# Gated queries and keys: from one float32 pass to three passes of heads and rests

**Trace summary.** How to read it: one execution, slowest core, us unless ns; L and a number is a source line. 1 busy time by engine, 2 the same in 40 slices (tenths; PEclk the granted TensorE clock), 3 DMA queues, 4 the chain that set the end, 5 groups by cost and what they waited for, 6 DMA issues and landing times.

```text
span 1510.7 us, 20256 instructions
## 1 busy us (share of the span) xinstructions
PE 1425.4 (94%) x6710; PEld 1037.1 (69%) x6710; DVE 1155.0 (76%) x1658; ACT 908.5 (60%) x1346; POOL 549.6 (36%) x240
## 2 busy tenths in 40 slices
PE   7999999998899999999799999999989899999996
PEld 4787465567577887777556864654766778887773
DVE  5797897333579999999758968963425899999996
ACT  5743355743557878788475533458235588778881
POOL 2432332060005655554542414311400166655544
PEclk9999999999989999999999999999999899999998
DMA  7342610413149999999651421105040599999994
GB/s 230 92 99 55 221 48 9 168 29 113 55 141 337 400 399 399 399 399 399 222 195 43 112 88 65 57 1 197 1 167 1 187 373 399 398 398 398 398 401 187
DMA packets 151483, 312.72 MB, mean 207 GB/s; under 512 B 33158, under 2 KB 46380, under 8 KB 151228
## 3 DMA queue, kind: packets, MB, share of 16 engines
q1 hardware_dynamic: 140300, 271.39, 49.7%
q0 software_dynamic: 6624, 24.12, 4.2%
q10 hardware_dynamic: 4496, 16.40, 2.7%
HBM read 287.76 MB, written 29.50 MB: 210 GB/s over the span
## 4 chain that ended last, share of the span: by engine, by line
PE 48%; DVE 23%; DMA 16%; issue 6%; ACT 6%; DVEq 1%; POOL 0%; SPq 0%; ACTq 0%; POOLq 0%
PE ps L709 13%; DMA arena<-in_w_down 10%; PE ps L727 7%; DVE rest_w_down L1434 7%; PE ps L1511 5%; DMA arena<-in_w_gate 4%; DVE rest_w_up L1434 3%; DVE rest_w_gate L1434 3%; PE ps L1533 3%; DVE xg_rest L1447 2%; PE ps L816 2%; PE ps L1627 2%; PE ps L730 2%; ACT head_w_down L1429 2%; PE ps L1646 1%
## 5 line engine op out<-in xcount | busy, mean ns | idle before, releaser
L2097 POOL TENSOR_TENSOR rest_w_down<-arena,head_w_down 128x2048 fp32r<-128x2048 f32 x30 | 188.9, 6296 | 194.5 <-ACT head_w_down L1429 194.5
L1434 DVE TENSOR_TENSOR rest_w_down<-arena,head_w_down 128x2048 fp32r<-128x2048 f32 x30 | 150.0, 5002 | 15.2 <-ACT head_w_down L1429 15.2
L1434 DVE TENSOR_TENSOR rest_w_gate<-arena,head_w_gate 128x2048 fp32r<-128x2048 f32 x64 | 145.8, 2279 | 0.1
L1434 DVE TENSOR_TENSOR rest_w_up<-arena,head_w_up 128x2048 fp32r<-128x2048 f32 x64 | 143.4, 2280 | 0.1
L1429 ACT ACTIVATE head_w_gate<-arena 128x2048 fp32r<-128x2048 f32 x60 | 114.8, 1919 | 41.4 <-DMA arena<-in_w_gate 41.4
L1429 ACT ACTIVATE head_w_down<-arena 128x2048 fp32r<-128x2048 f32 x60 | 115.2, 1926 | 37.8 <-DMA arena<-in_w_down 37.3
L1429 ACT ACTIVATE head_w_up<-arena 128x2048 fp32r<-128x2048 f32 x64 | 122.0, 1945 | 8.6 <-DMA arena<-in_w_up 8.6
L727 PE MATMUL ps<-hT,arena 128*128 128x512 f32 x224 | 107.7, 620 | 3.3 <-ACT arena L949 3.2
L1418 PE MATMUL ps<-head_w_gate,xg_head 128*128 128x512 f32 x256 | 104.3, 408 | 4.5 <-DVE xg_rest L1447 3.6
L1408 PE MATMUL ps<-head_w_down,he_head 128*128 128x512 f32 x240 | 99.6, 415 | 6.9 <-DVE rest_w_down L1434 4.4
L1420 PE MATMUL ps<-head_w_gate,xg_rest 128*128 128x512 f32 x256 | 100.2, 391 | 0.0
(11 more groups left out here) (380 smaller groups left out, 3514.2 us busy)
## 6 DMA issues: line engine op xcount, KB each, us to landing
arena<-in_w_gate SPq DMA_DIRECT2D x64, 1024.0 KB, 10.4
arena<-in_w_up SPq DMA_DIRECT2D x64, 1024.0 KB, 11.3
arena<-in_w_down SPq DMA_DIRECT2D x64, 1024.0 KB, 10.5
arena<-in_w_in SPq DMA_DIRECT2D x10, 1536.0 KB, 6.8
yrows<-yb ACTq DMA_DIRECT2D x30, 512.0 KB, 6.3
arena<-in_w_in SPq DMA_DIRECT2D x4, 2048.0 KB, 8.6
x<-in_x SPq DMA_DIRECT2D x8, 512.0 KB, 13.6
arena<-in_w_in SPq DMA_DIRECT2D x16, 256.0 KB, 4.7
```

Source lines behind the costliest of these rows:

```text
L1434: nc.vector.tensor_tensor(wl[q][:, c, :], raw[q][:, c, :], wh[q][:, c, :].bitcast(F32), ALU.subtract).then_inc(s_split[q], 1)
L2097: nc.gpsimd.tensor_tensor(wl[2][:, c, :], raw[2][:, c, :], wh[2][:, c, :].bitcast(F32), ALU.subtract)\
```

**Old kernel.**

| what | us |
|---|---|
| median of 3 runs (lowest to highest) | 1521.34 (1517.69 to 1522.93) |
| the profiled execution, its own time | 1513.06 |
| its span in the trace | 1510.7 |
| TensorE (PE) busy | 1425.4 (94%) |
| VectorE (DVE) busy | 1155.0 (76%) |
| ScalarE (ACT) busy | 908.5 (60%) |
| GpSimd (POOL) busy | 549.6 (36%) |

**Computes.**

```python
h = rms_norm(x, norm_mix[l])
z = h @ w_in[l]
(g_q, g_k, g_v, g_lr, g_r, d_q, d_k, d_v, i_q, i_k, i_w, c_u) = jnp.split(z, split_at, axis=-1)
log_a = jax.nn.log_sigmoid((g_lr @ gla_wa2[l] + gla_ba[l]).astype(jnp.float32)) / GLA_TAU
o_gla = gla_chunked(g_q.reshape(...), g_k.reshape(...), g_v.reshape(...), log_a.reshape(...))
...
o_dsa = dsa_attention(dq, dk, d_v.reshape(...), i_q.reshape(...), i_k, i_w * (IDX_HEADS ** -0.5), rel_bias, topk)
o_conv = conformer_conv(c_u, conv_w[l], conv_b[l], conv_ln_g[l], conv_ln_b[l])
mix = jnp.concatenate([o_gla..., o_dsa..., o_conv], axis=-1)
x = x + mix @ w_out[l]
```

**Modification.** Chunk 6 (`GATED_CHUNK`) is now multiplied in three passes as well. Its heads are made in eight pieces of two blocks by ScalarE in steps 0, 1, 4 and 5, and its rests by GpSimd in its loop's turns 2, 3, 6 and 7. The heads of `gq` lie in the place of `sq` and `rs`, those of `gk` in the place of `mixg`; the three passes read `hT_head` (in the place of `x`) and `hT_rest` (which overlaps `AT`) until `gk` is done. So three waits move from the end of `cg` to the products of `gk`: the reload of `x`, the first differences on VectorE, and GpSimd's clearing of `AT`. The assumed length of a part of `gq` and `gk` goes from 0.87 to 0.7.

```diff
+        gated_head = [nc.alloc_sbuf_tensor_at(f"gated_head{i}", [P, KD, 256], F32R, offset=at)
+                      for i, at in enumerate((place_of_sel + 4 * NT * S, place_of_mixg))]
...
-            LENGTH = dict(ca=0.7, cg=0.7, gq=0.87, gk=0.87, gr=0.87, gv=0.65, kt=0.6, upd=0.7, o=1.5)
+            LENGTH = dict(ca=0.7, cg=0.7, gq=0.7, gk=0.7, gr=0.87, gv=0.65, kt=0.6, upd=0.7, o=1.5)
...
+            GATED_CHUNK, PIECE = 6, 2
+            def gated_piece(name, c):
+                return (KD // PIECE) * (name == "gk") + c // PIECE
+            def gated_pieces_of(n):
+                return {0: (0, 1), 1: (2, 3), 4: (4, 5), 5: (6, 7)}.get(n, ())
...
@@ sync
-                sp.wait_ge(sN["proj_done"], done("cg"))
+                sp.wait_ge(sN["proj_done"], done("gk"))
                 for t in range(NT):
...
@@ tensor, split_project
+                        if chunk == GATED_CHUNK:
+                            pe.wait_ge(sN["gated_heads"], gated_piece(name, c) + 1)
+                            pe.wait_ge(sN["gated_rests"], gated_piece(name, c) + 1)
                         if kind == "T":
                             o, at = ps[n % 2][0:width, :], slice(col, col + width)
-                            pairs = ((wh[:, c, at], hT_head[:, c, :]), (wl[:, c, at], hT_head[:, c, :]), (wh[:, c, at], hT_rest[:, c, :]))
+                            hat = slice(col % 256, col % 256 + width) if chunk == GATED_CHUNK else at
+                            pairs = ((wh[:, c, hat], hT_head[:, c, :]), (wl[:, c, at], hT_head[:, c, :]), (wh[:, c, hat], hT_rest[:, c, :]))
...
@@ scalar
+                def gated_heads(piece):
+                    kind, rows, at = gated_at(piece)
+                    if piece == 0:
+                        act.wait_ge(s_w[k_of(GATED_CHUNK)], chunks_loaded(GATED_CHUNK))
+                    if piece == KD // PIECE:
+                        act.wait_ge(sN["proj_done"], done("cg"))
+                    nc.scalar.activation(gated_head[kind][:, rows, :], chunk_at(GATED_CHUNK)[:, rows, at], ACT.Copy)\
+                      .then_inc(sN["gated_heads"], 1)
...
                     turned(n)
+                    for piece in gated_pieces_of(n):
+                        gated_heads(piece)
...
@@ vector, differences
                     if v == 0:
-                        dve.wait_ge(sN["proj_out"], done("cg"))
+                        dve.wait_ge(sN["proj_done"], done("gk"))
...
@@ gpsimd, in the loop over the steps, behind bm of step n
+                    for piece in gated_pieces_of(n - 2):
+                        kind, rows, at = gated_at(piece)
+                        gp.wait_ge(sN["gated_heads"], piece + 1)
+                        nc.gpsimd.tensor_tensor(w_rest[k_of(GATED_CHUNK)][:, rows, at], chunk_at(GATED_CHUNK)[:, rows, at],
+                                                gated_head[kind][:, rows, :].bitcast(F32), ALU.subtract).then_inc(sN["gated_rests"], 1)
                     if n == LEV0:
-                        gp.wait_ge(sN["proj_out"], done("cg"))
+                        gp.wait_ge(sN["proj_done"], done("gk"))
                         do(nc.gpsimd.memset(AT, 0.0), "at_zero")
```

More of the change, by code:

```diff
@@ L206, in program @@
         sN = {n: sem(n) for n in (
-            "proj_done", "proj_out", "dots_done", "heads_in", "rests_in",
+            "proj_done", "proj_out", "dots_done", "heads_in", "rests_in", "gated_heads", "gated_rests",
             "relu_done", "relu_used", "causal_done", "conv_done", "sq_ready", "sum_done", "sums_root", "normed",
@@ L553, in program, with gated_at @@
                 work_of.append(mine)
+            GATED_CHUNK, PIECE = 6, 2
[3 more added lines that the diff above has]
+                return {0: (0, 1), 1: (2, 3), 4: (4, 5), 5: (6, 7)}.get(n, ())
+            def gated_at(piece):
+                kind, c = divmod(piece, KD // PIECE)
+                rows = slice(PIECE * c, PIECE * c + PIECE)
+                return kind, rows, slice(256 * kind, 256 * kind + 256)
             def ended_in(n):
@@ L692, in split_project @@
                             pe.wait_ge(sN["rests_in"], i)
+                    elif chunk == GATED_CHUNK:
+                        wh = gated_head[name == "gk"]
                     else:
@@ L721, in project @@
                     w = chunk_at(chunk)
-                    if chunk == 1 or chunk in SPLIT:
+                    if chunk == 1 or chunk in SPLIT or chunk == GATED_CHUNK:
                         split_project(n, chunks)
```

**Effect.** Run time went up by 0.61%.

| | median us | lowest to highest | runs |
|---|---|---|---|
| kernel before | 1520.08 | 1517.06 to 1526.47 | 8 |
| kernel after | 1529.90 | 1525.78 to 1533.33 | 8 |

The ratio is 1.0061 with a 95% interval of 1.0042 to 1.0080: slower, by 6 to 12 us. The profiled execution after took 1530.63 us, its span is 1528.8 us.

What follows compares the result with a forecast made beforehand. TensorE was taken to bound steps 4 to 8, VectorE those behind. TensorE's saving ends at VectorE; the moved wait delays the first merge 0.5 to 2 us, +1 to +4 us in two layers: 1523.5 us, range 1515.5 to 1530.5.

Steps and rivals of the forecast that it cites:

- TensorE saves 0.18 us a part, 5 to 6 us a layer: Products of `gq` and `gk`: three passes take 0.71 us a part against 0.89 in float32; 32 parts save 5.7 us a layer.
- The saving ends at VectorE, which has little more than 2 us a layer to give: From 201.0 us the chain is VectorE's; its earlier idle times are small, so little more than 2 us a layer passes on.
- The moved wait delays the masking of step 10, and costs more than the saving: GpSimd clears `AT` only after `gk`, holding step 10's bias tile; masking starts about 181.6 us instead of 178.2, 3.4 us late.
- Heads and rests fall into idle time of ScalarE and GpSimd: Heads of about 0.6 us each and rests of about 1.5 us each were to fit idle time of ScalarE and GpSimd.
- VectorE wins back its small idle times, so that the first merge comes only 0.5 to 2 us late: Before the first merge: VectorE regains 0.77 us, as much again, and some GpSimd overlap; merge 0.5 to 2 us after 201.0.

**Why the prediction was right in half of its mechanism and too small in its size.**

The prediction was 1523.5 us with a range of 1515.5 to 1530.5 us, 2 us above the 1521.3 us known of the kernel before. The measured time was 1529.9 us, 9.8 us above the kernel before (1520.1 us beside it). The direction was right. That the time lies inside the range, 0.6 us below its upper end, is owed to the width of the range: the sum behind it gave 1 to 4 us, and an outcome slower by over 0.3% had been given a chance of 0.29, less than the 0.51 for no change.

The main cause of the slower time is twofold, and both halves act on VectorE in steps 4 to 10. First, GpSimd's clearing of `AT` now waits for the end of `gk`, and the bias tile of step 10 stands behind it: with the clearing moved two steps later, and nothing else changed, the kernel took 1520.4 us in place of 1529.9. Second, GpSimd's rests slow VectorE's taps while both run: with the rests left out it took 1520.9 us. With both steps together it took 1514.4 us, against 1519.5 us for the kernel before, so the shorter products are worth some 5 us once neither stands in their way. From the masking of step 5 to the first merge of the gated attention, both layers together, the change cost 12.5 us; the later clearing alone gives back 8.1 us of it, leaving out the rests alone 6.5 us, both together 15.6 us.

**TensorE saves 0.18 us a part, 5 to 6 us a layer: right.** Six parts took 4.33 us after, 0.72 us each, and 5.35 us before, 0.89 each. With GpSimd's rests left out, `gk` ended 5.4 us earlier than before, counted from the masking of step 5.

**The saving ends at VectorE, which has little more than 2 us a layer to give: right.** With both costs removed, the time from the masking of step 5 to the first merge fell from 53.8 to 52.2 us only, 1.6 us a layer out of the 5 to 6 that TensorE saves. VectorE's waits between its first tap and the first merge added up to 3.5 us before, more than the two that were counted, but the difference went into instructions of VectorE that took longer beside GpSimd's work, as one of 1024 columns with 3.25 us in place of 1.22 us.

**The moved wait delays the masking of step 10, and costs more than the saving: right, but mis-sized.** It was to be 3.4 us late. From the masking of step 5 it came 188.05 - 150.67 = 37.4 us after and 178.22 - 147.24 = 31.0 us before: 6.4 us late. Most of the difference is the end of `gk`: it was to come 5 us earlier and came only 2.3 us earlier (34.5 us behind the masking of step 5 in place of 36.8), because TensorE had been held up on the way by VectorE's slowed taps. The clearing and the tile behind it were short by 0.3 to 0.4 us together, so little only because two errors cancel. The clearing was taken as 1.3 us, as GpSimd's 3.76 us busy in a stretch less two bias tiles of 1.23 us, and it takes 1.81 us: one of those two tiles had taken 0.73 us. The tile behind the clearing was taken as 1.2 us and took 0.73 us. What the wait does by itself was seen in the kernel before with only that wait moved: it took 1535.1 us.

**Heads and rests fall into idle time of ScalarE and GpSimd: this step failed.** The pieces were sized about right (a head 0.62 us, a rest 1.3 to 1.7 us), and GpSimd was idle indeed, 13.5 us ahead of these rests. But its two-input subtractions run beside six of VectorE's taps, of which five also read two tensors from SBUF, and the six took 8.8 us in place of 4.4 us. This price was put at nothing. An idle engine was read as free time, when its use costs a neighbour on the critical path. The Trainium skill states this on the page "SBUF — State Buffer", section "Who interferes with whom": a VectorE instruction with two SBUF inputs contends with a GpSimd instruction that reads SBUF, and not with one that only writes it. The trace agrees with both halves: beside the rests and the bias tiles between them the five taps with two inputs took 7.24 us in place of 3.85 us, while a tap that ran wholly beside the clearing of 1.81 us, which only writes, took the usual 0.75 us in the kernel before.

**VectorE wins back its small idle times, so that the first merge comes only 0.5 to 2 us late: this step failed.** From the masking of step 10 to the first merge it took 22.78 us in either kernel; nothing was won back, and the merge came 6.1 to 6.4 us late. VectorE's waits of 2.3 us on ScalarE and TensorE did vanish. In their place it waited 2.75 us for the diagonals. Those were late because TensorE had itself waited 4.4 us for the masking of step 11, with a granted clock of 0.50 (1.2 GHz) behind that and 6.41 us in place of 4.71 for the next 14 instructions. The overlap with GpSimd was no gain either: its product of `gq` and `gk` (1024 columns) now ran beside three taps of step 9, which took 4.55 us (2.59 before), where before it had run beside the instruction L1267, which took 2.71 us then and 1.22 us now. That a delayed VectorE stops TensorE through the pair of logits made two steps ahead, and that its clock then falls, was in no term of the sum. Idle products in the wait kept the clock up there, and 1.8 us came back up to the first merge, about what the prediction had counted on; but the clock fell 15 us later and the kernel took 1528.4 us. The page "TensorE: Matmul & The Clock Gate" of the Trainium skill, section "What's actually happening", has the half-rate state follow from idleness; the fall behind the wait of 4.4 us agrees. How short a wait is enough, the runs don't settle: with the clearing moved later the clock fell behind waits of 1.39 and 1.67 us, with the rests left out as well it stayed at 1.00 behind waits of 1.66 and 1.63 us. The fall 15 us behind the idle products came with TensorE busy by its records, and what brought it stays open.

**Left open.** The stretches of the traces add up to 12.5 us, the medians differ by 9.8 us (6 to 12 by the interval of the ratio). For the other kernels, too, the median lies 2 to 5 us lower than their stretches alone would have it, except for the one with idle products. The parts outside the steps vary by 3 us from run to run even for the kernel before, so the traces can't settle this rest.

**What to carry to other kernels.**

Before work is given to an idle GpSimd, look at what VectorE does in the same microseconds, and whether both read SBUF: price the new work by what it adds to VectorE, not by GpSimd's idle time. When a buffer is lent to new work and a wait moves with it, list what stands behind that wait in the program order of its engine; here moving an instruction that nobody needed yet behind two small tiles gave back 9 us. Where a delay touches two engines that wait for each other, assume that nothing is won back until a row shows who would be idle.

**What the runs showed of the hardware that was not expected.**

- VectorE's first tap reads one tensor and still slowed from 0.55 to 1.55 us beside GpSimd's subtraction.
- Waits of TensorE of 1.39 and 1.67 us were followed by the 1.2 GHz level (in the timeline the next 14 instructions of `gv` took 6.11 and 6.48 us), waits of 1.66 and 1.63 us at the same place in another kernel were not (4.78 us).
- GpSimd's product of 1024 columns (L1426) and three taps started within 0.6 us of each other; the three taps took 4.55 us, a single one of them 2.72 us in the chain of waits.
- In the kernel with idle products, with TensorE busy by its records in every microsecond from 193 to 218 us, the granted clock was 1.00, then 0.78, then 0.50 for ten microseconds. It had run ten extra float32 instructions from 188.5 to 193 us.
